# A decoder layer's step on eight cores: when weight slots are filled, and where the pooling turns stand

**Trace summary.** One profiled execution on the slowest core, in us unless ns is written; L12 is line 12 of the kernel. 1 busy time (PEld: TensorE's weight loads), 2 busy tenths in 40 slices (PEclk: granted clock), 3 DMA queues, 4 the chain that ended last, 5 costly groups with the idle time before them and its releaser, 6 DMA issues.

```text
span 830.6 us, 10226 instructions; the slowest of 8 cores (824.3 to 830.6 us)
## 1 busy us (share of the span) xinstructions
PE 798.1 (96%) x4400; PEld 563.6 (68%) x4400; DVE 486.3 (59%) x388; ACT 422.7 (51%) x367; POOL 31.2 (4%) x49
## 2 busy tenths in 40 slices
PE   4999999999999999999999999999999999999996
PEld 4999979877889868886425666666666665545553
DVE  4773343523433243331255888888888877777686
ACT  5832143414334214433127776777677666666666
POOL 0020000011000010101001000000000000000001
PEclk9999999999999999999999999999999999999998
DMA  9855355364532541999989999999999999999994
GB/s 253 288 163 191 95 184 217 104 232 140 194 112 87 170 135 42 315 326 347 313 276 309 346 340 343 316 347 339 346 324 335 336 343 345 329 331 340 345 335 132
DMA packets 34767, 215.17 MB, mean 259 GB/s; under 512 B 4962, under 2 KB 5012, under 8 KB 15634
## 3 DMA queue, kind: packets, MB, share of 16 engines
q1 hardware_dynamic: 32210, 204.26, 73.1%
q0 software_dynamic: 2224, 9.70, 3.9%
q10 hardware_dynamic: 288, 0.55, 0.3%
HBM read 212.73 MB, written 1.78 MB: 258 GB/s over the span
## 4 chain that ended last, share of the span: by engine, by line
PE 72%; DMA 21%; ACT 3%; DVE 3%; issue 0%; POOL 0%; DVEq 0%; SPq 0%; ACTq 0%
PE psum L605 18%; PE psum L607 17%; PE psum L606 17%; DMA w_raw_low_place<-in_w_down 8%; PE psum L679 5%; DMA w_raw<-in_w 4%; DMA general<-in_w_up 4%; DMA pooling_memory<-in_w_up 4%; PE psum L613 3%; PE psum L641 2%; PE psum L620 2%; PE psum L848 1%; ACT w_hi L573 1%; PE psum L1143 1%; PE psum L912 1%; ACT w_hi_more L573 1%
## 5 line engine op out<-in xcount | busy, mean ns | idle before, releaser
L578 DVE TENSOR_TENSOR w_lo_in<-w_raw,w_hi_in 128x1536 fp32r<-128x1536 f32 (+3 forms) x57 | 94.9, 1671 | 149.1 <-ACT w_hi_in L573 148.7
L605 PE MATMUL psum<-w_hi_in,inputs_split 128*128 128x384 f32 (+4 forms) x432 | 151.5, 351 | 0.7 <-ACT general L1283 0.7
L606 PE MATMUL psum<-w_hi_in,inputs_split 128*128 128x384 f32 (+4 forms) x432 | 146.2, 339 | 0.0
L607 PE MATMUL psum<-w_lo_in,inputs_split 128*128 128x384 f32 (+4 forms) x432 | 146.2, 339 | 0.0
L573 ACT ACTIVATE w_hi_in<-w_raw 128x1536 fp32r<-128x1536 f32 (+3 forms) x57 | 79.6, 1405 | 128.4 <-PE psum L607 63.4
L605 PEld LDWEIGHTS psum<-w_hi_in,inputs_split 128*128 128x128 f32 (+2 forms) x432 | 77.8, 180 | 22.5 <-issue 19.8
L605 PE MATMUL psum<-w_hi,h_high_part 128*72 128x512 f32 x220 | 87.3, 397 | 4.8 <-DVE w_lo L578 4.6
L607 PE MATMUL psum<-w_lo,h_high_part 128*72 128x512 f32 x220 | 86.6, 394 | 0.0
L606 PE MATMUL psum<-w_hi,h_low_part 128*72 128x512 f32 x220 | 86.4, 393 | 0.0
L606 PEld LDWEIGHTS psum<-w_hi_in,inputs_split 128*128 128x128 f32 (+2 forms) x432 | 78.0, 180 | 3.0 <-issue 0.2
L607 PEld LDWEIGHTS psum<-w_lo_in,inputs_split 128*128 128x128 f32 (+2 forms) x432 | 77.7, 180 | 2.9
(11 more groups left out here) (290 smaller groups left out, 1180.8 us busy)
## 6 DMA issues: line engine op xcount, KB each, us to landing
w_raw<-in_w SPq DMA_DIRECT2D x47, 768.0 KB, 6.2
general<-in_w_gate SPq DMA_DIRECT2D x15, 1024.0 KB, 22.3
general<-in_w_up SPq DMA_DIRECT2D x12, 1024.0 KB, 25.6
general<-in_w_down SPq DMA_DIRECT2D x11, 1024.0 KB, 32.3
w_raw_low_place<-in_w_down SPq DMA_DIRECT2D x9, 1024.0 KB, 32.5
w_raw_high_place<-in_w_up SPq DMA_DIRECT2D x7, 1024.0 KB, 32.6
w_raw_high_place<-in_w_down SPq DMA_DIRECT2D x7, 1024.0 KB, 25.1
w_raw<-in_w_gate SPq DMA_DIRECT2D x6, 1024.0 KB, 27.9
```

Of the source, the lines that this page charges most:

```text
L578: dve.tensor_tensor(w_lo[split_slot(i)][:, x], raw[raw_slot(i)][:, x], w_hi[split_slot(i)][:, x].bitcast(F32), ALU.subtract).then_inc(wlo_ ...
L605: pe.matmul(out, a_hi_, b_hi_, start=first, stop=False, skip_group_check=True)
L606: pe.matmul(out, a_lo_, b_hi_, start=False, stop=False, skip_group_check=True)
L607: return pe.matmul(out, a_hi_, b_lo_, start=False, stop=last, skip_group_check=True)
```

**Old kernel.**

| | before |
|---|---|
| time, median of 3 runs | 833.49 us |
| profiled execution | 832.38 us |
| its span on the slowest core (core 5) | 830.6 us (cores 824.3 to 830.6) |
| TensorE products busy | 798.1 us, 96% |
| VectorE, ScalarE busy | 486.3 us, 422.7 us |
| HBM read | 212.73 MB |

**Computes.**

```python
h = rmsnorm(x, norm1_g)
qa, ka, va, ub, qc, kc, vc, rc, ga = split(h @ w_in)      # 2048 -> 5136 columns
# A: dilated window attention, 6 heads x 128: patterns (128,1), (512,4), (2048,16),
#    joined by their softmax denominators; decode reads cached keys and values
out_a = combine(dilated(qa, ka, va, w, d) for w, d in patterns)
# B: trailing means over 2/4/8/16 rows minus the token, a 128x128 map for each of 4 groups, a scale
out_b = pool_mix(concat(pool_buf, ub)) * pool_scale
# C: gated linear attention, 4 heads, keys 96, values 192
g = log_sigmoid(ga @ w_gate2 + b_gate) / 16
#    S_t = diag(exp(g_t)) S_{t-1} + k_t^T v_t ;  o_t = q_t S_t
out_c = rms_per_head(gla(qc, kc, vc, g, S0)) * gla_norm_g * silu(rc)
x = x + concat(out_a, out_b, out_c) @ w_o                 # 2048 x 2048
h2 = rmsnorm(x, norm2_g)
x = x + (silu(h2 @ w_gate) * (h2 @ w_up)) @ w_down        # 2048 -> 5632 -> 2048
y = rmsnorm(x, final_norm_g)
```

**Patch.** The first v0 chunk is loaded into the extra slot (20) instead of its place in the ring of three; the output-projection chunk that uses slot 20 is loaded two v0 chunks later. The two output-projection chunks in the table and the pooling memory are issued ahead of the last five input chunks rather than of the last three. The turn of the pooling inputs and the pooling product are called after a tile inside a pass instead of after the pass. ScalarE scales the decode rows and the first two tiles of vc0 before it copies the decode output. The feed-forward slots 9, 21 and 22 wait each for their own readers, and 21 comes before 9; the result of C moves within the same memory. One more feed-forward chunk is split ahead of the second norm's squares.

```diff
-RAW_FF = (11, 6, 10, 9, 21, 22, 4, 20, 13, 5, 12, 3, 7, 8)
+RAW_FF = (11, 6, 10, 21, 9, 22, 4, 20, 13, 5, 12, 3, 7, 8)
 def raw_slot(i):
     if i < N_IN:
-        return (i + 2) % 3
+        return (i + 2) % 3 if i != AT["v0", 0] else 20
...
 def before(slot_of, i):
+    if i == N_IN:
+        return AT["v0", 0]
...
-        oc = area(CV, base=azb)
+        oc = area(CV, base=9936)
...
-            elif raw_slot(i) in (9, 21, 22):
+            elif raw_slot(i) == 21:
+                sp.wait_ge(o_mm, 1)
+            elif raw_slot(i) == 9:
+                sp.wait_ge(o_mm, 1)
                 sp.wait_ge(st_out, 32)
+            elif raw_slot(i) == 22:
                 sp.wait_ge(o_tr, 1)
+                sp.wait_ge(st_out, 32)
...
-                if i == AT["v0", 0]:
+                if i == AT["v0", 2]:
                     load(sp, N_IN)
...
-            for i in range(AT["vc0", 2], N_IN - 3):
+            for i in range(AT["vc0", 2], N_IN - 5):
                 load(sp, i)
-            for i in (N_IN + 4, N_IN + 12, N_IN + 1, N_IN - 3, N_IN - 2, N_IN + 2, ...
+            for i in (N_IN + 4, N_IN + 12, N_IN - 5, N_IN + 1, N_IN - 4, N_IN - 3, N_IN - 2, N_IN + 2, ...
...
+            def values_and(t, more):
+                return lambda: (decode_values(t), more())
...
-            by_tokens(pe, "vc0", 1, TILES, ALL, None, values_of(0, 1, 2, 3) | {4: u_turn})
+            by_tokens(pe, "vc0", 1, TILES, ALL, None, values_of(0, 1, 2, 3) | {0: values_and(0, u_turn)})
             gates(0)
             gates(1)
-            by_tokens(pe, "vc0", 2, TILES, ALL, None, values_of(4, 5, 6, 7) | {4: pool_maps})
+            by_tokens(pe, "vc0", 2, TILES, ALL, None, values_of(4, 5, 6, 7) | {1: values_and(5, pool_maps)})
...
-            def scaled_gla(name, dst, w, done):
-                for t in range(3):
+            def scaled_gla(name, dst, w, done, t0=0):
+                for t in range(t0, 3):
...
+            scaled_decode("vc0", vc[OWN:MINE, 4, 0:BW], ALL[4], OWN, BW)
+            for t in range(2):
+                tile("vc0", t)
+                scaled(vc[:, t, 0:BW], ALL[t], P, BW, t, vc_ev)
             act.wait_ge(d_o, 1)
...
             split_high(act, END["vc0"] + 1)
-            scaled_decode("vc0", vc[OWN:MINE, 4, 0:BW], ALL[4], OWN, BW)
-            scaled_gla("vc0", vc[:, :, 0:BW], BW, vc_ev)
+            scaled_gla("vc0", vc[:, :, 0:BW], BW, vc_ev, 2)
...
-            split_high(act, N_FFN0 + 3)
+            split_high(act, N_FFN0 + 4)
...
-            split_low(dve, N_FFN0 + 3)
+            split_low(dve, N_FFN0 + 4)
```

More of the change, by code:

```diff
@@ L723, in _ @@
             sp.dma_start(o_u, u_tok[PRIOR:MINE_U, :]).then_inc(u_out, 16)
-            for i in range(AT["vc0", 2], N_IN - 3):
+            for i in range(AT["vc0", 2], N_IN - 5):
                 load(sp, i)
-            for i in (N_IN + 4, N_IN + 12, N_IN + 1, N_IN - 3, N_IN - 2, N_IN + 2, N_IN + 3, N_IN - 1, N_IN + 14, N_IN + 15,
+            for i in (N_IN + 4, N_IN + 12, N_IN - 5, N_IN + 1, N_IN - 4, N_IN - 3, N_IN - 2, N_IN + 2, N_IN + 3, N_IN - 1, N_IN + 14, N_IN + 15,
                       N_IN + 5, N_IN + 6, N_IN + 11, N_IN + 13, *range(N_IN + 7, N_IN + 11), *range(N_FFN0, N_CHUNKS)):
```

**Effect.** The edit saved 0.67% of the run time.

| | before | after |
|---|---|---|
| time, median of 7 runs | 833.49 us | 829.03 us (826.57 to 831.36) |
| ratio | | 0.9933, 95% interval 0.9905 to 0.9961 |
| profiled execution | 832.38 us | 831.36 us |
| cores in it, mean of eight | 827.4 us (824.3 to 830.6) | 823.3 us (818.7 to 829.5) |

The kernel is faster by 4.5 us in the medians (0.5%) and by 0.7% by the ratio, which is one of means.

What follows compares the result with a forecast made beforehand. The prediction took TensorE to bound the kernel before about 427 us and transfers after. Waits of 3.7 us plus half the lost clock, 2.3 us, gave 833.5 - 6.0 = 827.5 us, range 823.5 to 831.5 us.

Steps and rivals of the forecast that it cites:

- the end follows TensorE's time before about 427 us: Up to the load issued at 427.26 us, TensorE sets when slots come free; time saved there shortens the kernel by as much.
- bytes fetched earlier count for nothing: Table, pooling and state slots filled earlier mostly stand ready sooner and shorten nothing; counted as zero.
- the queue is about empty when the last stretch opens: At about 427 us few transfers were left in the queue, so earlier fetches would not shorten the end; no size of its own.
- the two limits: TensorE, without a pause from 330 us, opens the last stretch at about 427 us; from there full DMA engines bound it.
- the waits of 0.8 and 1.0 us go: Gate products right after a pooling turn and pooling product no longer wait for ScalarE's copies; both waits counted whole.
- half of the lost clock comes back: Around the three waits 1.3 + 1.7 + 1.7 = 4.7 us of cycles were lost; half, 2.3 us, was counted.
- the waits lowered it: TensorE's lowered granted clock around the three waits was taken to come from them; 4.7 us of lost cycles hung on it.
- the v0 chunk in the extra slot takes off 1.9 us and a share of 1.3 us of clock: The second v0 chunk's slot is no longer held by the first; 1.9 us counted whole, half of 1.3 us of clock.
- the sum of 6.0 us: Whole gain forecast: three waits, 3.7 us, plus half of the lost clock, 2.3 us; at most 8.4 us.
- the pooling product, feared as the way to a slower kernel: Mid-pass it waits for VectorE's pooling steps, 1 us plus 1.7 us of clock, about 836 us; slower by over 0.2%: 0.06.

**Why the prediction was right in its time and wrong in one of its terms.**

The kernel went from 833.49 to 829.03 us; 827.5 us had been forecast, within 823.5 to 831.5 us. The main cause is that the pooling turn and the pooling product no longer stand directly ahead of the gate products that need ScalarE's copies of them. TensorE waited there for 1.8 us, and its clock fell after these waits. With these moves and ScalarE's new order alone the kernel before fell by 5.7 us (829.4 to 823.7 us); with all the rest of the change and not these its ratio was 1.0013 (0.9965 to 1.0062), no gain that can be told from nothing.

- That the end follows TensorE's time before about 427 us: right. The first feed-forward load that needs an output-projection chunk's slot goes out 5.8 us earlier in the mean of the cores (424.2 to 418.3 us), and the cores end 4.1 us earlier. With TensorE's waits filled with unused products, with the two pooling calls moved alone, and with them and ScalarE's order it came 3.2, 5.7 and 6.8 us earlier (against the one trace of the kernel before, of another chip), and the time fell by 3.1, 4.4 and 5.7 us.
- That bytes fetched earlier count for nothing: right within what the runs resolve. With the changed loads alone the two output-projection chunks in the table and the pooling memory were issued at about 308 instead of 331 us on core 2, the DMA engines idled more later (350 to 360 us: share 1.00 before, 0.87 then), and the time did not move clearly (ratio 1.0020, 0.9969 to 1.0070). That the queue is about empty when the last stretch opens had no row to show it; the trace does: on core 2 of the kernel before the DMA share is 0.25 from 426 to 428 us, against 1.02 from 424 to 426 us. It shows too that the engines are nearly full ahead of that stretch already (share 0.94 from 330 to 427 us on core 5), so the two limits lie closer together than the prediction had them.
- That the waits of 0.8 and 1.0 us go: right, and a third of 0.7 us went that had not been counted, for ScalarE's scaling of the first vc0 tiles. Together TensorE won 2.5 us of idle time between 270 and 330 us on every core.
- That half of the lost clock comes back: too little for these waits. The granted clock there rose from 0.94 on five cores and 0.97 on three to 1.00 on all, which is 60 x (5 x 0.06 + 3 x 0.03) / 8 = 2.9 us in the mean; half of 1.7 + 1.7 us, read on the slowest core, had been counted. That the waits lowered it was a guess when it was written; filling them with unused products restored the clock on every core and took 3.1 us off the time.
- That the v0 chunk in the extra slot takes off 1.9 us and a share of 1.3 us of clock: this step failed. Only four of the eight cores had that wait (1.4 to 1.9 us), and only one lost clock in it. What they gained was lost again, not always on the same core, 60 to 95 us later in waits for cached keys: with this part alone the one wait falls from 0.8 to 0.2 us in the mean of the cores, the other rises from 0.4 to 1.1 us, and the ratio is 1.0016 (0.9961 to 1.0071). That the sum of 6.0 us still came out near the 4.5 us measured was luck in its parts: what was missing here was made up by the clock and by the third wait.
- That the pooling product, feared as the way to a slower kernel, would wait inside the pass: it did not; from 270 to 330 us TensorE was busy for 60.00 of 60 us on every core.

What stays open: the whole change gained 4.5 us and the pooling part alone 5.7 us on another chip. The intervals overlap (0.9905 to 0.9961 and 0.9851 to 0.9944), and whether the rest of the change costs something beside the turns was not tried on one chip. In the traces before and after, the load that opens the last stretch comes 5.8 us earlier but the end only 4.1 us, as the stretch from there to the end takes 405.0 instead of 403.2 us in the mean, 409 us on cores 2 and 3; why is open too. Nor is it settled what delays the cached keys. The DMA engines are busier while they arrive (share 0.60 from 140 to 210 us on cores 2 and 3 after, 0.53 and 0.48 before) but move about as much (166 and 164 GB/s, 178 and 161 before), so it is not simply more bytes in that stretch.

**What to carry to other kernels.**

Where a stretch bound by transfers follows one bound by an engine, look for what opens it: there a slot that TensorE held opened it, so 2.5 us of TensorE's idle time 100 us earlier counted, and two chunks of 1 MB fetched 20 us earlier did not. Put a product whose result another engine must copy a few tiles ahead of its consumer, and price a short wait with the clock that it can cost: here two waits of 0.8 and 1.0 us carried 2.9 us of lowered clock in the mean of the cores. A wait that only some cores have, on a queue with another wait behind it, is worth less than its row says; look at all cores before it enters a sum.

**What the runs showed of the hardware.**

A wait of 0.8 us was enough on five of eight cores to halve TensorE's granted clock for some 3 us, and unused products in the place of this wait and of one of 1.0 us made the kernel 3.1 us faster. The same wait doesn't always do it: on the other three cores the clock stayed at 1.00 after the 0.8 us and fell only after the 1.0 us, so they lost about half as much; and a wait of 0.7 us at about 325 us left the clock of core 5 at 1.00. Equal kernels on the eight cores end up to 11 us apart in one execution (818.7 to 829.5 us), with 402 to 409 us from the load that opens the transfer-bound stretch to the end, so a gain of 4 us is read more surely from the mean of the cores (817.5 to 818.1 us with the pooling calls and ScalarE's order moved, 822.2 to 825.5 us before) and from that load than from one execution's slowest core.
